# DVE adds up eight blocks of squares ahead of the product with ones, and the pages are gathered in three steps

**Trace summary.** How to read it: one execution, slowest core, us unless ns; L and a number is a source line. 1 busy time by engine, 2 the same in 40 slices (tenths; PEclk the granted TensorE clock), 3 DMA queues, 4 the chain that set the end, 5 groups by cost and what they waited for, 6 DMA issues and landing times.

```text
span 449.8 us, 8227 instructions; the slowest of 8 cores (440.5 to 449.8 us)
## 1 busy us (share of the span) xinstructions
PE 424.2 (94%) x3411; PEld 390.7 (87%) x3411; DVE 215.9 (48%) x535; ACT 129.8 (29%) x262; POOL 57.2 (13%) x88
## 2 busy tenths in 40 slices
PE   6899996999999689998999999999999999999994
PEld 6899996996898367677999997899999999999994
DVE  2779746534492866732532235433343333333334
ACT  2590001025632555635212344320210000001112
POOL 3020000018421445425000000000000000000000
PEclk9699996999999999998999999999999999999999
DMA  7994097947975000001885874655778988888821
GB/s 209 311 327 79 2 181 231 240 140 272 250 286 185 5 3 0 1 1 51 295 279 179 287 236 166 190 192 192 240 274 281 285 284 298 285 275 297 299 90 49
DMA packets 30189, 87.13 MB, mean 194 GB/s; under 512 B 9101, under 2 KB 10969, under 8 KB 29112
## 3 DMA queue, kind: packets, MB, share of 16 engines
q1 hardware_dynamic: 26344, 74.78, 52.5%
q0 software_dynamic: 2544, 10.69, 7.4%
q10 hardware_dynamic: 1264, 1.13, 1.6%
HBM read 82.42 MB, written 3.64 MB: 191 GB/s over the span
## 4 chain that ended last, share of the span: by engine, by line
PE 83%; DVE 8%; DMA 5%; ACT 2%; issue 1%; POOL 1%; DVEq 0%; SPq 0%; ACTq 0%
PE ps L959 18%; PE ps L545 10%; PE ps L574 9%; PE ps L967 9%; PE ps L649 6%; PE ps L919 5%; PE ps L867 5%; PE ps L662 3%; DMA weight_ring<-in_w_rest 3%; PE ps L787 3%; PE ps L799 3%; DMA weight_ring<-in_w_fm 2%; PE ps L689 2%; PE ps L884 2%; PE ps L829 1%
## 5 line engine op out<-in xcount | busy, mean ns | idle before, releaser
L959 PE MATMUL ps<-from_compression,weight_ring 128*128 128x134 f32 x704 | 84.3, 277 | 0.4 <-issue 0.4
L959 PEld LDWEIGHTS ps<-from_compression,weight_ring 128*128 128x128 f32 x704 | 82.3, 189 | 0.6 <-issue 0.6
L988 DVE TENSOR_TENSOR weights_low<-weight_ring,weights_high 128x1024 fp32r<-128x1024 f32 (+2 forms) x23 | 27.3, 1188 | 61.7 <-ACT weights_high L1445 61.6
L967 PE MATMUL ps<-biases,weight_ring 128*128 128x134 f32 x352 | 43.6, 277 | 0.0
L1445 ACT ACTIVATE weights_high<-weight_ring 128x1024 fp32r<-128x1024 f32 (+2 forms) x25 | 25.6, 1028 | 58.8 <-PE ps L649 26.6
L967 PEld LDWEIGHTS ps<-biases,weight_ring 128*128 128x128 f32 x352 | 41.7, 190 | 0.0
L1639 ACT ACTIVATE values<-values,small 128x134 f32<-128x134 f32 x22 | 9.0, 409 | 102.9 <-DVE values L1399 102.9
L1391 DVE TENSOR_TENSOR values<-ps,root 128x134 f32<-128x134 f32 x22 | 6.5, 297 | 53.2 <-PE ps L959 53.2
L545 PE MATMUL ps<-from_compression,weight_ring 128*128 128x134 f32 x256 | 30.0, 278 | 0.3 <-DVE from_compression L1328 0.3
L545 PEld LDWEIGHTS ps<-from_compression,weight_ring 128*128 128x128 f32 x256 | 29.7, 189 | 0.5 <-DVE from_compression L1328 0.5
L574 PE MATMUL ps<-tokens_high,weights_low 128*128 128x388 f32 (+3 forms) x88 | 25.4, 330 | 0.0
(11 more groups left out here) (326 smaller groups left out, 835.3 us busy)
## 6 DMA issues: line engine op xcount, KB each, us to landing
weight_ring<-in_w_up SPq DMA_DIRECT2D x22, 512.0 KB, 4.8
weight_ring<-in_w_gate SPq DMA_DIRECT2D x22, 512.0 KB, 4.8
weight_ring<-in_w_down SPq DMA_DIRECT2D x22, 512.0 KB, 4.9
weight_ring<-in_w_fm SPq DMA_DIRECT2D x12, 512.0 KB, 11.7
weight_ring<-in_w_mk SPq DMA_DIRECT2D x8, 512.0 KB, 5.7
weight_ring<-in_w_o SPq DMA_DIRECT2D x8, 512.0 KB, 4.8
weight_ring<-in_w_xq SPq DMA_DIRECT2D x8, 512.0 KB, 4.6
weight_ring<-in_w_mv SPq DMA_DIRECT2D x8, 512.0 KB, 4.7
```

Of the source, the lines that this page charges most:

```text
L959: last = nc.tensor.matmul(bank[2 * s + j % 2][:, 0:NQ], w[:, k, :], HN[:, k, :], start=k == 0, stop=k == KD - 1)
L967: last = nc.tensor.matmul(bank[4 + o // 2][:, NQ * (o % 2):NQ * (o % 2 + 1)], w[:, 0, P * o:P * (o + 1)], ACTS[(j - 1) % 3], start=j == 1 ...
L988: tt(to, ring.at(i), high, ALU.subtract).then_inc(w_low_v, 1)
```

**Old kernel.**

- time, median of 3 (range): 452.45 us (450.47 to 453.55)
- the profiled execution: 451.65 us, span 449.8 us on its slowest core
- spans of the 8 cores: 440.5 to 449.8 us
- granted TensorE clock, mean per core: 0.979 to 0.991
- PE busy: 424.2 us (94%), 3411 instructions
- DVE / ACT / POOL busy: 215.9 / 129.8 / 57.2 us
- chain that ended last: PE 83%, DVE 8%, DMA 5%, ACT 2%

**Task.**

```python
def _layer_prompt(x, mem, p, rel_bias):
    h = _rmsnorm(x, p['g_mix'])
    u, v, q, kc, vc, ks, vs, kw, vw, gates = _split_in(h @ p['w_in'])
    a_out, _ = _gmlp_mixer(u, v, p)
    b_out = _nsa_prompt(q, kc, vc, ks, vs, kw, vw, gates, p, rel_bias)
    x = x + _mix_out(a_out, b_out, p)          # norm 0: _rmsnorm(a_out), _rmsnorm(b_out)
    mk, mv = _mem_kv(mem, p)                   # norm of the memory
    x = x + _cross_attend(_rmsnorm(x, p['g_xa']), mk, mv, p)      # norm 1
    f, conv_new = _conv_ffn(_rmsnorm(x, p['g_ffn']), ..., p)      # norm 2
    return x + f, (...)                        # norm 3 follows outside
```

**Patch.** For the memory and for the norms 0, 1 and 2, VectorE adds the eight blocks of squares in three steps (four, two, one block; for norm 0 two steps in each half), and TensorE does one matmul with ones (two for norm 0). Norm 3 stays as it was. The sum of norm 2 moves on TensorE from behind the first up product to behind the first gate product. The row numbers of the pages are made earlier on VectorE, and each page is gathered once the `rest` chunk has been used that was the last to read the memory under it: three pages after the first, four after the second, one after the third, where all eight waited for the third. The loads of `ws` and `causal` come behind the gathers on GpSimd's queue.

```diff
--- before.py
+++ after.py
@@ -317,7 +317,8 @@
             "sel_scored", "win_scored", "sel_biased", "win_biased", "sel_exped", "win_exped", "sel_scaled", "win_scaled"))
         turned, copied_a, copied_v, pv_done, o_copied, sel_bias_put, win_bias_put, gate_set, sel_factor, win_factor = (S(f"a_{n}") for n in (
             "turned", "copied_a", "copied_v", "pv_done", "o_copied", "sel_bias_put", "win_bias_put", "gate_set", "sel_factor", "win_factor"))
-        n_sq, n_sum, n_root, n_ready = (S(f"norm_{n}") for n in ("squares", "sums", "roots", "ready"))
+        n_sq, n_sum, n_root, n_ready, n_folded = (S(f"norm_{n}") for n in ("squares", "sums", "roots", "ready", "folded"))
+        mem_folded = S("mem_folded")
         mk_taken, mv_taken, mv_taken_a = (S(n) for n in ("mk_taken", "mv_taken", "mv_taken_a"))
         x_added, xq_taken = (S(n) for n in ("x_added", "xq_taken"))
         x_scored, x_max, x_exp, x_probs, x_turned, x_copied, x_pv, x_o = (S(f"x_{n}") for n in (
@@ -449,15 +450,16 @@
                 pool.wait_ge(split_made, 2)
                 pool.wait_ge(fm_stored, 16)
                 pool.dma_start(MN, I["mem_t"]).then_inc(mem_came, 16)
+                pool.wait_ge(idx_made, 1)
+                for c, free in enumerate(((0, 4, 5), (1, 2, 6, 7), (3,))):
+                    pool.wait_ge(ring.used, at["rest"] + c + 1)
+                    for b in free:
+                        nc.gpsimd.indirect_dma_start(pages[:, b, :], None, I["pool"], bass.IndirectOffsetOnAxis(ap=idx[:, b:b + 1], axis=0)
+                                                     ).then_inc(pages_came, 16)
                 pool.wait_ge(own_came, 128)
                 pool.dma_start(ws[:, :, :], I["ws_t"]).then_inc(ws_came, 16)
                 pool.dma_start(caus, I["causal"]).then_inc(ws_came, 16)
 
-                pool.wait_ge(idx_made, 1)
-                pool.wait_ge(ring.used, at["v"])
-                for b in range(NPAGE):
-                    nc.gpsimd.indirect_dma_start(pages[:, b, :], None, I["pool"], bass.IndirectOffsetOnAxis(ap=idx[:, b:b + 1], axis=0)
-                                                 ).then_inc(pages_came, 16)
                 for to, of in late[:2]:
                     pool.dma_start(to, of).then_inc(late_came, 16)
                 pool.wait_ge(ring.used, at["u"])
@@ -663,10 +665,8 @@
                             if k == KD - 1 and t < 2:
                                 last.then_inc(v_done, 1)
                     last.then_inc(ring.used, 1)
-                pe.wait_ge(mem_sq_made, 1)
-                for k in range(KD):
-                    last = nc.tensor.matmul(bank[6][:, 0:MEM], ones[:, :], mem_sq[:, k, :], start=k == 0, stop=k == KD - 1)
-                last.then_inc(mem_sum, 1)
+                pe.wait_ge(mem_folded, 1)
+                nc.tensor.matmul(bank[6][:, 0:MEM], ones[:, :], mem_sq[:, 0, :], start=True, stop=True).then_inc(mem_sum, 1)
 
                 products("u", 4, lambda o: bank[2 + o][:, 0:NQ], HQ, lambda o: pe.wait_ge(rest_taken, 9))
 
@@ -875,13 +875,12 @@
                 def sums(m):
 
                     if m < 3:
-                        pe.wait_ge(n_sq, m + 1)
+                        pe.wait_ge(n_folded, m + 1)
                     for h in range(2 if m == 0 else 1):
-                        ks_ = range(4 * h, 4 * h + 4) if m == 0 else range(KD)
-                        for k in ks_:
+                        for k in (4 * h,) if m < 3 else range(KD):
                             if m == 3 and k % 2 == 0:
                                 pe.wait_ge(n_sq, m + 1 + k // 2)
-                            last = nc.tensor.matmul(norm_bank(m)[:, NQ * h:NQ * (h + 1)], ones[:, :], SQ[:, k, :], start=k == ks_[0], stop=k == ks_[-1])
+                            last = nc.tensor.matmul(norm_bank(m)[:, NQ * h:NQ * (h + 1)], ones[:, :], SQ[:, k, :], start=k == 0 or m == 0, stop=k == KD - 1 or m < 3)
                     last.then_inc(n_sum, 1)
 
 
@@ -958,7 +957,7 @@
                                     pe.wait_ge(gained, k + 1)
                                 last = nc.tensor.matmul(bank[2 * s + j % 2][:, 0:NQ], w[:, k, :], HN[:, k, :], start=k == 0, stop=k == KD - 1)
                             last.then_inc(ring.used, 1)
-                            if j == 0 and s == 0:
+                            if j == 0 and s == 1:
                                 sums(2)
                     if j:
                         w = ring.take(pe, at[f"down{j - 1}"])
@@ -1043,6 +1042,8 @@
                 for n in range(3, 6):
                     take_keys(n)
                 fold_squares(2)
+                dve.wait_ge(ids_came, 32)
+                ts(idx[:, :], page_ids[:, :], float(PAGE), iota, ALU.mult, ALU.add).then_inc(idx_made, 1)
                 dve.wait_ge(xq_came, 16)
                 tt(HQ[:, :, :], XQ[:, :, :], gains[:, 0, :].unsqueeze(2).to_broadcast([P, KD, NQ]), ALU.mult).then_inc(hq_made, 1)
                 reciprocal(2)
@@ -1092,8 +1093,6 @@
                     last = tt(MB[rows, C_CMP + CFAR:C_END], MB[rows, C_CMP + CFAR:C_END], SB[rows, y:(y - 16 * 16 if y >= 16 * 16 else None):-16], ALU.add)
                 link(last)
 
-                dve.wait_ge(ids_came, 32)
-                ts(idx[:, :], page_ids[:, :], float(PAGE), iota, ALU.mult, ALU.add).then_inc(idx_made, 1)
                 dve.wait_ge(fm_taken, len(units) + 4)
                 dve.wait_ge(set_up, 3)
                 for g in range(HKV):
@@ -1124,6 +1123,10 @@
 
                 low(at["v"] + 2)
                 low(at["v"] + 3)
+                dve.wait_ge(mem_sq_made, 1)
+                for n in (4, 2):
+                    link(tt(mem_sq[:, 0:n], mem_sq[:, 0:n], mem_sq[:, n:2 * n], ALU.add))
+                tt(mem_sq[:, 0], mem_sq[:, 0], mem_sq[:, 1], ALU.add).then_inc(mem_folded, 1)
                 sv, nm, ssq, sd, rsd = (lnst[:, i] for i in range(5))
                 for t, (_, n) in enumerate(v_tiles):
                     dve.wait_ge(v_act, t + 1)
@@ -1327,7 +1330,19 @@
                             link(nc.vector.reciprocal(RN[:, g, :], RN[:, g, :]))
                         stt(HN[:, k, :], x(k), gains[:, gain, k:k + 1], RN[:, g, :], ALU.mult, ALU.mult).then_inc(n_ready, 1)
 
+                def fold(m):
+                    dve.wait_ge(n_sq, m + 1)
+                    if m:
+                        link(tt(SQ[:, 0:4], SQ[:, 0:4], SQ[:, 4:8], ALU.add))
+                        link(tt(SQ[:, 0:2], SQ[:, 0:2], SQ[:, 2:4], ALU.add))
+                        tt(SQ[:, 0], SQ[:, 0], SQ[:, 1], ALU.add).then_inc(n_folded, 1)
+                    else:
+                        of = SQ.rearrange("p (g k) n -> p g k n", g=2)
+                        link(tt(of[:, :, 0:2], of[:, :, 0:2], of[:, :, 2:4], ALU.add))
+                        tt(of[:, :, 0], of[:, :, 0], of[:, :, 1], ALU.add).then_inc(n_folded, 1)
+
                 low(mk_chunk(2))
+                fold(0)
                 norm(0, lambda k: U[:, k, :] if k < 4 else BT[:, k - 4, :], 1, 2)
 
                 def residual(name, to, gain_too=False, between={}):
@@ -1343,6 +1358,7 @@
 
                 residual("o", lambda o: bank[o % 4][:, 0:NQ], between={3: mk_chunk(3), 5: mk_chunk(4)})
                 dve.wait_ge(x_added, KD)
+                fold(1)
                 norm(1, lambda k: XQ[:, k, :], 2)
                 for c in range(MK_B, KD):
                     low(mk_chunk(c))
@@ -1379,6 +1395,7 @@
                     w = 3 if b < 2 else 2
                     copy(OX[:, 3 * b:3 * b + w, :], bank[4 + b][:, 0:NQ * w].rearrange("p (c n) -> p c n", c=w)).then_inc(x_o, 1)
                 residual("xo", lambda o: bank[o % 4][:, 0:NQ], True)
+                fold(2)
                 dve.wait_ge(n_root, 3)
                 link(nc.vector.reciprocal(RN[:, 0, :], RN[:, 0, :]))
 
@@ -1481,7 +1498,7 @@
                 split(at["v"])
                 split(at["v"] + 1)
                 act.wait_ge(mem_came, 16)
-                act.wait_ge(idx_made, 1)
+                act.wait_ge(strips_made, 1)
                 go(mem_sq, MN, ACT.Square).then_inc(mem_sq_made, 1)
                 act.wait_ge(rest_taken, 9)
                 for g in (GT[:, :], GTS[:, :]):
```

**Effect.** Change in run time: +1.2%.

The changed kernel took 457.0 us (median of 4 runs, 456.0 to 459.7), the kernel before 451.9 us beside it: a ratio of 1.0115, 95% interval 1.0074 to 1.0156. It is slower by 1.2%, outside the range that was given. In some executions of a kernel the cores of one die run slower than those of the other; medians and ratios leave these executions out. TensorE executes 54 fewer instructions and is still busy for as long as before: 424.7 us against 424.2 us.

What follows compares the result with a forecast made beforehand. TensorE was taken to bound the kernel, with 83% of the chain of waits. Terms of -1.5 + 0.5 - 0.4 gave -1.4 us, with shorter queues -1.6 us: 450.9 us, 8 times in 10 between 448.6 and 453.4 us.

Steps and rivals of the forecast that it cites:

- direct effect at the memory: Memory's sum of squares: about 3.0 us fewer matmuls, but VectorE's chain sets the pages' compression, so TensorE idles 3 us; gain 0.
- The half clock: Behind new holes at 131 and 216 us TensorE might run at half pace: about 2.3 us each, time about 455.5 us.
- shorter queues: Closing allowance in the sum, at no named place: a little won, taking the total from -1.4 to -1.6 us.
- Norm 0: Additions behind the subtraction ending at 216.44 us take some 1.1 us; root and first o product start later: 0.5 us lost.
- Norm 1: Sixteen rows of 2.00 us become two; additions end as TensorE gets there, xq product not held up: 1.5 us won.
- Norm 2: TensorE saves 1.6 us ahead of the first down product, which waits for activations coming 0.2 us later: some 0.4 us won.
- The gathers: Earlier page gathers land before a wait that VectorE reaches late anyway: 0.

**Why the prediction was wrong.**

**The main cause.** The change is slower because seven of eight matmuls were taken from a place where TensorE did not set the pace. VectorE, which normalizes the values and the memory and only then lays out the pages, sets the start of the pages' compression. The 3.0 us that the single product saved became 2.4 to 3.0 us of idle TensorE ahead of that compression, and behind the hole the clock fell to its lower level: the compression took about 9.0 us and not 7.4 us in six cores of eight. On the slowest core the stretch from the `v` products to attention took 60.9 us and not 57.9 us: 1.6 us of it is the compression, and the rest goes with further stretches at the lower clock in attention, which came in 32 of 32 cores of the kernels with the hole and in 17 of 32 without. Three measurements show the cause. With the eight matmuls for the memory back, no additions there, and all else as in the changed kernel, it took 453.2 us, 0.9998 of the kernel before. With the additions kept and the hole filled by seven matmuls without use it took 453.7 us, 1.0029 of it. And the kernel before, with nothing but seven of these matmuls left out, took 456.8 us, 1.0095 of its time, for 3 us less work.

**The forecast of the direct effect at the memory (gain 0) held.** It said that VectorE's chain ends the wait and that the additions fit into VectorE's idle time. The pages' compression started 18.05 us behind the start of the sum, against 18.15 us before (slowest cores).

**The step that failed is the one that left this hole without a price.** The sum put the hole of 3 us at the memory at nothing. The half clock was named as the strongest way to end slower, at 2.3 us for each of the holes at the memory and at norm 0, or 455.5 us, but it stood outside the sum, with a chance of 0.05 for a loss over 1%. It rested on one case in the trace of before, which was misread: TensorE was said to be mostly idle from 200 to 208 us and then at half pace for some 4.6 us. The trace has it otherwise (slowest core):

```profile
core 5: us, PE busy (x) PEld busy (x) DVE busy (x) ACT busy (x) POOL busy (x), PEclk, DMA share, GB/s
200.00:208.00 8.00, 6.11 (x65) 4.21 (x65) 5.00 (x11) 6.36 (x9) 2.25 (x1) 1.00 0.01 3
...
210.00:213.00 3.00, 3.00 (x16) 3.00 (x15) 0.00 (x0) 0.34 (x2) 1.59 (x3) 0.51 0.40 93
```

and in its timeline, with the idle time before the row in brackets:

```profile
208.24 0.36 PE L867 MATMUL ps<-memory_high,weights_high 128*128 128x256 f32 x1 [1.53 <-POOL weights_low L443]
```

TensorE was busy for 6.11 of these 8 us, with small matmuls, and its longest gap was 1.53 us; the rows at half pace run from 209.6 to 213.0 us. So a gap half as long as the new one already stood ahead of a lower clock, and 3 us of idle time was no safe size. The traces with the new hole show what it did: in each of the four kernels that have it (the changed one, the same with norm 0 put back, the same with the gathers put back, and the kernel before with one matmul) six or seven cores of eight ran the compression at reduced clock, 25 of 32, and none did in the four kernels without it (before, memory part put back, hole filled, memory part and norm 0 put back). The time is that of the slowest core, and in each of the four the slowest core was among those.

The sum also took off 0.2 us for shorter queues; no row stood behind that, and no run shows it.

**Norm 0 was mis-sized: 0.5 us lost was forecast, 1.9 us measured.** From the first memory-key product to the `xq` product the fastest core of the changed kernel took 34.30 us; with norm 0 alone put back to eight matmuls without additions it took 32.44 us. The chain of waits of the changed kernel, core 3, which had no half clock ahead of it in this stretch (start us, us, what):

```profile
198.72 3.08 PE ps L867 x24
...
206.25 0.45 DVE from_compression L1342
...
206.84 0.69 PE ps L883 x4
207.53 4.35 PE ps L867 x24
211.88 14.68 PE ps L547 x128
```

and that of the kernel before, core 1:

```profile
199.29 5.89 PE ps L867 x48
205.19 1.85 PE ps L884 x16
...
207.06 0.49 ACT root L1594
```

The sum ends 8.81 us behind the first memory-key product, against 7.74 us: 1.1 us later, twice the forecast. The additions themselves took the 1.1 us that were forecast (0.71 and 0.44 us on the slowest core), and the steps from one to the next and on to TensorE came on top. The other 0.8 us is the clock again: TensorE idled 2.2 us for the additions, the 24 rows behind took 4.35 us where such rows take 2.83 us at full clock, and the `o` product ended 19.0 us behind the sum, where it ended 18.2 us behind it with norm 0 put back.

**Norm 1: 1.5 us won was forecast, 1.0 us measured.** The wait for the additions (0.3 us) and the length of a lone pair of rows (0.50 us, not an eighth of 2.00 us) eat the difference. From the first memory key to `xq` it was, with norm 0 put back, 32.44 us against 33.45 us before.

**Norm 2: 0.4 us won was forecast, 0.1 us measured.** The direction and the wait for the activations were right; TensorE idled 1.24 us there, of 1.6 us saved. From the first to the third up product it was 10.95 us against 11.07 us.

**The gathers: 0 was forecast, and nothing was seen.** With all eight put back behind the last `rest` product the changed kernel took 456.7 us, ratio 1.0081 (1.0044 to 1.0118), not to be told from the changed one.

**What stays open.** Part of the loss lies far behind the change. From the cross scores to the FFN, with the same instructions, the mean of the cores rose from 52.2 to 53.4 us: the second half of the products with the memory's values took 5.3 to 6.8 us instead of 3.8 us in seven cores of eight, in two of eight before. With memory part and norm 0 both put back this stage took 54.8 us, and the kernel 454.3 us (ratio 1.0046, 1.0006 to 1.0086), though it has less to do than the kernel before. The clock there changes with edits in earlier stages; the runs do not show why. Nor is it shown why 7 of 32 cores with the hole kept their clock in the compression. So it is not shown what the gains at norms 1 and 2 are worth alone.

**What to carry to other kernels.**

Before work is taken from the busiest engine, look at what ends the next wait: where another engine sets it, the saving turns into a hole, and here a hole of 2.4 to 3.5 us on TensorE was followed by the lower clock in 25 cores of 32, and the time grew. Price such a hole in the sum (here 1.6 us in the rows right behind it, 3.3 to 3.8 us in the whole time), and keep or move useful matmuls into it, or shorten the other engine's chain first. With a metric that is the slowest of eight cores, what most cores suffer counts in full, and a gain in one stage can vanish in the clock of the next.

**What was not expected of the hardware.**

- Seven matmuls whose result nobody reads made the kernel 3.3 us faster (457.0 to 453.7 us); leaving out seven that are needed made the kernel before 5.1 us slower (451.8 to 456.8 us).
- The clock fell behind small matmuls too, without a gap. Behind 32 rows with 4 columns each the 32 rows with 130 columns took 3.83 us in six cores of the kernel before and 5.47 us in the other two; on the latter:

```profile
285.87 3.63 PE L942 MATMUL ps<-biases,wide 128*128 128x4 f32 x32
289.35 5.47 PE L940 MATMUL ps<-biases,wide 128*128 128x130 f32 x32
```

- The granted clock is a matter of one core: in one execution of the changed kernel core 3 had 0.987 and a span of 441.1 us, core 0 had 0.962 and 456.1 us.
